# Attention of a prompt: the product of probabilities and values as three 16-bit matmuls

### What does this kernel compute?

```python
def _masked_softmax(s, mask):
    s = jnp.where(mask, s, NEG_BIG)
    m = jnp.max(s, -1, keepdims=True)
    e = jnp.where(mask, jnp.exp(s - m), 0.0)
    return e / jnp.maximum(jnp.sum(e, -1, keepdims=True), 1e-30)

def _attend(q, k, v, mask):
    s = jnp.einsum('...tgrd,...sgd->...tgrs', q, k).astype(jnp.float32) * HEAD_DIM ** -0.5
    p = _masked_softmax(s, mask[..., :, None, None, :])
    return jnp.einsum('...tgrs,...sgd->...tgrd', p.astype(v.dtype), v)
...
    o = gates[..., 0:1] * o_c + gates[..., 1:2] * o_s + gates[..., 2:3] * o_w
```

### Which lines change?

The probabilities go to a float32 staging buffer, of which there are two, used by the key tiles in turn. ScalarE copies them from there into a bf16 tensor `p_hi`, and GpSimd subtracts that from the staged probabilities, into a second bf16 tensor `p_lo`. The values are split by GpSimd once for each group, into fp16 `v_hi` and bf16 `v_lo`. `attend` makes three 16-bit matmuls for each block, `p_hi v_hi`, `p_hi v_lo` and `p_lo v_hi`, and waits for `prob_lo` in place of `exp_done`. GpSimd's addition of a head's output comes after the subtractions of the next head. The rest of the edit places buffers in memory that the probabilities held.

```diff
--- before.py
+++ after.py
...
@@ -1214,15 +1214,20 @@
     LAST = KVH * GRP - 1
     with ExitStack() as own:
         sb = lambda n, s, t=F32: core.sb(n, s, t, own)
-        vg = sb("v_group", [P, 4, 2, VD])
-        kcc = sb("kc_split", [P, KVH * 32], F16)
-        kc2 = sb("kc_upper", [P, KVH * 32], F16)
         vcz = sb("vc_by_tile", [P, KVH, 4, DH])
         mc, sc = sb("max_cmp", [P, U]), sb("sum_cmp", [P, U])
-        nident = sb("neg_ident", [P, P], BF16)
         keys2 = sb("keys_and_ones", [P, 2, SEQ], F16)
         mx = sb("row_max", [P, 2, 4, P], BF16)
-        pT = space.rearrange("p (y j t) -> p y j t", y=2, j=4)
+        ROW0 = (0, 1024, 1792, 2304, 2560)
+        row = lambda x, j: x[:, ROW0[j]:ROW0[j + 1]].rearrange("p (y t) -> p y t", y=2)
+        p_hi, p_lo = (space[:, k * 1280:(k + 1) * 1280].bitcast(BF16) for k in range(2))
+        stage_even = sb("prob_stage", [P, 2, SEQ])
+        staged = lambda j: (space[:, 2560:3328].rearrange("p (y t) -> p y t", y=2) if j % 2 else stage_even
+                            )[:, :, 0:SEQ - j * P]
+        v_hi = space[:, 3328:3588].bitcast(F16).rearrange("p (j y d) -> p j y d", j=4, y=2)
+        v_lo = space[:, 3588:3848].bitcast(BF16).rearrange("p (j y d) -> p j y d", j=4, y=2)
+        kcc, kc2 = space[:, 3848:3912].bitcast(F16), space[:, 3912:3976].bitcast(F16)
+        nident = space[:, 3976:4040].bitcast(BF16)
         coef = sb("coef", [P, 2, 4])
 
         part = at.qkv[:, 0:4, KS:VS].rearrange("p i (u y d) -> p u y i d", u=2, y=2)
@@ -1331,12 +1336,14 @@
 
                 def attend(n):
                     for i in range(4):
-                        pe.wait_ge(exp_done, 4 * n + i + 1)
+                        pe.wait_ge(prob_lo, 4 * n + i + 1)
                         for y in range(2):
+                            out = ps[:, OUTB + y, i * VD:(i + 1) * VD]
                             for j in range(i + 1):
-                                last = pe.matmul(ps[:, OUTB + y, i * VD:(i + 1) * VD],
-                                                 pT[:, y, j, i * P:(i + 1) * P], vg[:, j, y, :],
-                                                 start=(j == 0), stop=(j == i))
+                                hi, lo = (row(x, j)[:, y, (i - j) * P:(i - j + 1) * P] for x in (p_hi, p_lo))
+                                pe.matmul(out, hi, v_hi[:, j, y, :], start=(j == 0), stop=False)
+                                pe.matmul(out, hi, v_lo[:, j, y, :], start=False, stop=False)
+                                last = pe.matmul(out, lo, v_hi[:, j, y, :], start=False, stop=(j == i))
                     last.then_inc(attended, 1)
 
                 row_scores(0, 0)
@@ -1384,7 +1391,7 @@
                         pe.wait_ge(cmp_step, 3)
                         pe.wait_ge(s.vc_moved, 1)
                     if hh == 0:
-                        pe.wait_ge(v_staged, 2 * g + 2)
+                        pe.wait_ge(v_staged, 4 * g + 4)
                     attend(n)
                     if n < LAST:
                         turn_shifts(n + 1)
@@ -1422,10 +1429,13 @@
                 def expo(n, j):
                     act.wait_ge(keys_scored, 4 * n + j + 1)
 
+                    act.wait_ge(prob_lo, since(4 * n + j - 1))
+                    b = (j % 2) * 2
+                    act.activation(staged(j), ps[:, b:b + 2, j * P:SEQ], ACT.Exp, scale=SCALE
+                                   ).then_inc(exp_done, 1)
+                    act.wait_ge(exp_done, 4 * n + j + 1)
                     act.wait_ge(attended, since(n))
-                    b = (j % 2) * 2
-                    act.activation(pT[:, :, j, j * P:SEQ], ps[:, b:b + 2, j * P:SEQ], ACT.Exp, scale=SCALE
-                                   ).then_inc(exp_done, 1)
+                    act.copy(row(p_hi, j), staged(j)).then_inc(prob_hi, 1)
 
                 def exp_of_cmp(g):
                     act.wait_ge(cmp_step, 5 * g + 3)
@@ -1603,24 +1613,40 @@
                 pool.tensor_copy(keys2[0:DH, :, :], kk[0:DH, :, 0, :]).then_inc(keys2_set, 1)
                 pool.wait_ge(keys2_set, 3)
                 pool.memset(vcz[:, :, :, :], 0.0).then_inc(vc_cleared, 1)
-                pool.memset(vg[:, :, :, DH:VD], 1.0).then_inc(core.sig("ones_set"), 1)
-                for g in range(KVH):
-                    if g:
-                        pool.wait_ge(attended, 4 * g)
+                pool.memset(v_hi[:, :, :, DH:VD], 1.0).then_inc(core.sig("ones_set"), 1)
+                pool.memset(v_lo[:, :, :, DH:VD], 0.0).then_inc(core.sig("ones_set"), 1)
+
+                def split_values(g):
+                    pool.wait_ge(attended, 4 * g)
                     for y in range(2):
                         v = at.qkv[:, 0:4, g * DH + (VS, VW)[y]:(g + 1) * DH + (VS, VW)[y]]
-                        pool.tensor_copy(vg[:, :, y, 0:DH], v).then_inc(v_staged, 1)
-                    for hh in range(4):
-                        n = 4 * g + hh
-                        if hh == 3 and g + 1 < KVH:
-                            pool.wait_ge(keys_scored, 16 * (g + 1))
-                            pool.tensor_copy(keys2[0:DH, :, :], kk[0:DH, :, g + 1, :]).then_inc(keys2_set, 1)
-                        pool.wait_ge(out_set, 2 * g + 2)
-                        pool.wait_ge(parts_taken, n + 1)
-                        for y in range(2):
-                            o = out_group(g)[:, :, hh * DH:(hh + 1) * DH]
-                            pool.wait_ge(parts_added, since(2 * n + y))
-                            pool.tensor_tensor(o, o, part[:, hh % 2, y, :, :], ALU.add).then_inc(parts_added, 1)
+                        pool.tensor_copy(v_hi[:, :, y, 0:DH], v).then_inc(v_staged, 1)
+                        pool.wait_ge(v_staged, 4 * g + 2 * y + 1)
+                        pool.tensor_tensor(v_lo[:, :, y, 0:DH], v, v_hi[:, :, y, 0:DH], ALU.subtract
+                                           ).then_inc(v_staged, 1)
+
+                def add_parts(n):
+                    g, hh = n // GRP, n % GRP
+                    pool.wait_ge(out_set, 2 * g + 2)
+                    pool.wait_ge(parts_taken, n + 1)
+                    for y in range(2):
+                        o = out_group(g)[:, :, hh * DH:(hh + 1) * DH]
+                        pool.wait_ge(parts_added, since(2 * n + y))
+                        pool.tensor_tensor(o, o, part[:, hh % 2, y, :, :], ALU.add).then_inc(parts_added, 1)
+                for n in range(LAST + 1):
+                    g, hh = n // GRP, n % GRP
+                    if hh == 0:
+                        split_values(g)
+                    for j in range(4):
+                        pool.wait_ge(prob_hi, 4 * n + j + 1)
+                        pool.tensor_tensor(row(p_lo, j), staged(j), row(p_hi, j), ALU.subtract
+                                           ).then_inc(prob_lo, 1)
+                    if hh == 3 and g + 1 < KVH:
+                        pool.wait_ge(keys_scored, 16 * (g + 1))
+                        pool.tensor_copy(keys2[0:DH, :, :], kk[0:DH, :, g + 1, :]).then_inc(keys2_set, 1)
+                    if n:
+                        add_parts(n - 1)
+                add_parts(LAST)
                 cast_lo(core, pool, 1, -1, 0, core.starts[1])
 
 
```

More of the change, by code:

```diff
@@ L1197, in attention @@
     ps = core.ps
-    names = ("vc_cleared", "keys_cleared", "v_staged", "kc_hi", "kc_lo", "vc_staged", "vc_turned",
+    names = ("prob_hi", "prob_lo", "vc_cleared", "keys_cleared", "v_staged", "kc_hi", "kc_lo", "vc_staged", "vc_turned",
              "vc_by_tile", "cmp_scored", "cmp_step", "cmp_recip", "exp_cmp", "cmp_turned", "cmp_moved", "cmp_out",
@@ L1201, in attention @@
              "parts_taken", "parts_added", "out_turned", "out_hi", "out_lo", "tables_set")
-    (vc_cleared, keys_cleared, v_staged, kc_hi, kc_lo, vc_staged, vc_turned, vc_by_tile, cmp_scored, cmp_step,
+    (prob_hi, prob_lo, vc_cleared, keys_cleared, v_staged, kc_hi, kc_lo, vc_staged, vc_turned, vc_by_tile, cmp_scored, cmp_step,
      cmp_recip, exp_cmp, cmp_turned, cmp_moved, cmp_out, out_set, scored, maxed, shift_turned, shift_moved,
```

### Where does the old version spend its time?

The page is one execution under the profiler, slowest core; times in us unless marked ns, Lnnn a source line. Parts: engine busy times, 40 slices in busy tenths (PEclk is TensorE's granted clock), DMA queues, the critical chain, the costliest instruction groups (busy, mean ns, idle before and its releaser), DMA issues. The chain is left out here.

```text
span 1648.1 us, 33467 instructions
## 1 busy us (share of the span) xinstructions
PE 1536.0 (93%) x13268; PEld 1251.8 (76%) x13268; DVE 764.8 (46%) x1282; ACT 588.7 (36%) x1064; POOL 612.3 (37%) x484
## 2 busy tenths in 40 slices
PE   5999987999997899999999979999897999999997
PEld 5888655777776678888888858878585888888886
DVE  3432575555644665344432360454446644443224
ACT  4232452333343443333322243444334433333121
POOL 1542221111114275555643243322234655455330
PEclk9999997999998999999999999999899999999999
DMA  5641807222224213333342123433131333334311
GB/s 164 155 125 55 215 1 255 77 87 69 77 66 128 65 50 105 94 96 96 115 116 84 48 51 90 141 106 111 54 89 40 109 95 89 102 103 119 89 41 55
DMA packets 222904, 157.64 MB, mean 96 GB/s; under 512 B 8714, under 2 KB 217258, under 8 KB 222466
## 3 DMA queue, kind: packets, MB, share of 16 engines
q1 hardware_dynamic: 220172, 148.34, 30.6%
q0 software_dynamic: 2624, 7.79, 2.0%
HBM read 145.41 MB, written 19.02 MB: 100 GB/s over the span
## 5 line engine op out<-in xcount | busy, mean ns | idle before, releaser
L283 POOL TENSOR_TENSOR wlo<-wst,whi 128x1024 bf16<-128x1024 f32 (+1 forms) x180 | 416.9, 2319 | 452.9 <-ACT whi L272 452.8
L299 PE MATMUL ps<-hhi,whi 128*128 128x272 f16 x1742 | 487.2, 280 | 8.7 <-PEq L185 8.7
L301 PE MATMUL ps<-hhi,wlo 128*128 128x272 f16 x1742 | 487.1, 280 | 0.0
L300 PE MATMUL ps<-hlo,whi 128*128 128x272 bf16 x1742 | 487.1, 280 | 0.0
L272 ACT CAST whi<-wst 128x1024 f16<-128x1024 f32 (+1 forms) x180 | 196.9, 1103 | 189.2 <-PE ps L301 171.2
L299 PEld LDWEIGHTS ps<-hhi,whi 128*128 128x128 f16 x1742 | 170.8, 98 | 42.7 <-issue 9.9
L299 PE MATMUL ps<-g_hi,whi 128*128 128x272 f16 x704 | 196.4, 279 | 0.0
L300 PE MATMUL ps<-g_lo,whi 128*128 128x272 bf16 x704 | 196.4, 279 | 0.0
L301 PE MATMUL ps<-g_hi,wlo 128*128 128x272 f16 x704 | 196.4, 279 | 0.0
L300 PEld LDWEIGHTS ps<-hlo,whi 128*128 128x128 f16 x1742 | 170.8, 98 | 33.5
L301 PEld LDWEIGHTS ps<-hhi,wlo 128*128 128x128 bf16 x1742 | 170.8, 98 | 31.7
(11 more groups left out here) (427 smaller groups left out, 2513.5 us busy)
## 6 DMA issues: line engine op xcount, KB each, us to landing
wst<-in_ffn_w_up SPq DMA_DIRECT2D x88, 512.0 KB, 3.9
wst<-in_ffn_w_down SPq DMA_DIRECT2D x32, 704.0 KB, 4.6
wst<-in_gla_w_in SPq DMA_DIRECT2D x24, 512.0 KB, 3.8
wst<-in_nsa_w_in SPq DMA_DIRECT2D x20, 512.0 KB, 5.2
out_win_s<-in_state_win_kv SPq DMA_DIRECT2D x8, 1016.0 KB, 17.0
chunks_then_keys<-in_cache_nsa_kv POOLq DMA_DIRECT2D x16, 256.0 KB, 3.8
wst<-in_cache_nsa_kv SPq DMA_DIRECT2D x32, 128.0 KB, 2.2
wst<-in_state_win_kv SPq DMA_DIRECT2D x8, 512.0 KB, 4.2
```

The source lines that it names most:

```text
L283: pool.tensor_tensor(core.wlo[:, k, 0:w], core.wst[:, k, 0:w], core.whi[:, k, 0:w], ALU.subtract).then_inc(core.w_lo, 1)
L299: pe.matmul(out, a_hi, b_hi, start=start and j == 0, stop=False)
L300: pe.matmul(out, a_hi, b_lo, start=False, stop=False)
L301: last = pe.matmul(out, a_lo, b_hi, start=False, stop=stop and j == n - 1)
```

### How fast was the old version?

| | before |
|---|---|
| median of 3 runs | 1648.94 us (1647.62 to 1650.94) |
| the profiled execution | 1649.77 us |
| its span in the profile | 1648.1 us |
| TensorE busy | 1536.0 us (93%) |
| VectorE busy | 764.8 us (46%) |
| ScalarE busy | 588.7 us (36%) |
| GpSimd busy | 612.3 us (37%) |
| exponentials of the prompt's attention, first to last start | 261.2 to 488.6 us |

### What did the forecast say?

TensorE was taken to bound the stage, busy 28.91 of 30 us. Per head 2.7 us saved less about 0.9 of waits leaves 1.8, times 16 heads 29 us: 1620 us predicted, range 1605 to 1638.

### What happened to the run time?

The edit saved 0.55% of the run time.

The changed kernel takes 1640.24 us (median of 5 runs, 1639.46 to 1641.54) against 1648.94 us before (five runs by now, 1647.30 to 1650.94), a ratio of 0.9945 with a 95% interval of 0.9931 to 0.996. It is faster by 8.7 us, where 29 were forecast, and it lies above the forecast range of 1605 to 1638 us.

What follows compares the result with a forecast made beforehand.

Steps and rivals of the forecast that it cites:

- what the forecast had counted as waits: In each head, 0.7 to 1.2 us of TensorE's 2.7 us saving come back as waits, on average about 0.9.
- both engines have room for that: ScalarE's casts (2.6 us a head) and GpSimd's subtractions (5.4) fit, with 10.59 and 4.42 us busy in 30.
- the sum: Per head, 2.7 us leave TensorE and about 0.9 return as waits; 1.8 us times 16 heads leaves 29 us.
- TensorE's saving: Values' product: 60 16-bit matmuls at 33 ns, 2.0 us, replace 4.66 us a head; 2.7 us a head removed.
- The chain of exponential, cast and subtraction: In each head, third exponential ends about 5 us after the first's start, last subtraction about 8; about 0.9 us returns.
- The way to the other side: Subtractions, casts and semaphores in a row take over 15 us a head, idle TensorE loses clock: 1657 us; slower, chance 0.07.
- its second half: In the changed stage, an idle TensorE loses clock; no separate size given.

### Why the forecast had the direction right and the size wrong

**The main cause of the outcome.** The change takes 2.8 us of work a head from TensorE, 42 us in 15 heads, and those heads got 12.8 us shorter (212.3 us after 225.1). GpSimd's new subtractions take 26 us back: with these left out, the 15 heads took 186.1 us and the kernel 1613.4. About 15 of the 26 are what the forecast had counted as waits. The other 11, and with them most of what the forecast missed in the heads, came back through VectorE, which the subtractions hold. Two VectorE operations on 16 numbers a partition, with all operands in SBUF, went from 175 and 186 ns to 1343 and 1011 ns in the mean: the long ones end when the GpSimd subtraction beside them ends. The row maxima behind them come late, TensorE waits up to 3.1 us in the first head of each group, and its clock is at half for 3.4 to 6.8 us. Those heads grew from 16.1 us to between 16.6 and 17.6. With only these 16 sums moved to the accumulation memory, the operations took 182 and 185 ns, those heads 13.1 to 13.2 us, the 15 heads 201.3 us, and the kernel 1623.4 us instead of 1640.2 (5.6 of these 17 us lie outside the heads and are not explained). Put alone into the kernel before, subtractions that nobody waits for made it slower by 18.4 us, and with the same move of the sums by 6.5 us.

The Trainium skill, "SBUF — State Buffer", section "Who interferes with whom", states the rule: VectorE's second pair of SBUF ports is GpSimd's only one; an operation of VectorE in a mode that uses both pairs, or one with two SBUF inputs while the GpSimd operation reads SBUF, excludes the GpSimd operation for the whole instruction, and the one that starts second waits. The trace agrees: a hold of up to 1.73 us for a 0.18 us operation, none of the reduction beside it (674 and 673 ns before and after), none with the sums in the accumulation memory, and in the other direction 1.12 instead of 0.67 us for a GpSimd subtraction beside a VectorE product.

**The step that failed: "both engines have room for that".** The forecast read GpSimd's 4.42 us of busy time in 30 as free capacity, priced the subtractions only as links of a chain, and put what GpSimd's busy time does to another engine at nothing, without a reason. GpSimd did have room for itself (20.15 us in 30 afterwards). It is VectorE that paid, an engine which the sum does not contain at all, and in the first head of each group small operations in SBUF stand in front of what TensorE needs. The runs showed 11.0 us for this in 15 heads, and the kernel 16.8 us faster once the sums were moved.

The trace of the kernel before had a sign of it. A scalar operation on 2 numbers a partition took 631 to 639 ns in each of its eight times, and ended each time with one of GpSimd's output additions, as here at 324.1 us. In the changed kernel, where these additions come at another time, it mostly takes 146 ns:

```profile
L1868 DVE TENSOR_SCALAR s_coef<-s_sums 128x2 f32<-128x2 f32 x7 | 4.4, 635 | 0.0
```

```profile
323.45 0.64 DVE L1868 TENSOR_SCALAR s_coef<-s_sums 128x2 f32<-128x2 f32 x1
323.34 0.73 POOL L1623 TENSOR_TENSOR qkv<-qkv 128x256 f32<-128x256 f32 x1 [8.68 <-issue]
```

**TensorE's saving: right.** The forecast put 60 matmuls at 33 ns each, 2.0 us a head; they follow each other at 30 ns and take 1.83 us. 2.8 us a head were saved where 2.7 were forecast.

**The chain of exponential, cast and subtraction: right.** Forecast was the end of the third exponential about 5 us after the start of the first and of the last subtraction about 8; measured 5.0 and 7.65. The chain was to give back 0.9 us a head. With the sums moved, 15 heads took 201.3 us, 1.0 a head more than without the subtractions, and 1.6 a head less than before, where 1.8 was forecast. Some luck is in this average: in the fourth head of each group 1.0 us of the loss is another hold, two copies within SBUF that GpSimd makes 1.0 us longer. There is luck, too, in that kernel's 1623.4 us, 3 us from the forecast 1620, because of the 5.6 us outside the heads. A third staging buffer, which takes the third exponential out of the chain, brought 0.5 to 0.9 us a head in three heads of four, and the kernel to 1629.4 us. The average hid how unequal the heads are: the fourth of each group gained 0.1 us, the third 1.9.

**The way to the other side: did not come, though its second half did.** The forecast feared that the chain would take over 15 us a head and that an idle TensorE would lose clock. The heads took 14.2 us on average, and only the first of the groups took over 15, because of VectorE. The clock was lost, at waits that came from VectorE: its mean over 180 us of the stage was 0.96 instead of 1.00, and 1.00 again with the sums moved.

### What carries over to other kernels?

Before work is put on an idle GpSimd, look at what VectorE does at that time: here its copies, scalar operations and two-input operations whose operands all lie in SBUF took until the GpSimd instruction under way ended, however small they were, and a long GpSimd instruction made a long wait. Such a hold shows in the profile as busy time of VectorE, not as idle time: compare the mean of the same small operation before and after. A small operand in the accumulation memory avoided the hold; moving 16 numbers was worth 17 us here, of which 11 can be traced to the heads, more than the whole gain of the change. And an engine at 96% that is relieved keeps the gain only as far as the engines that feed it keep up: waits of about 3 us also cost half the clock for 3 to 7 us.

### What did the runs show of the hardware that was not expected?

- In the product, 16-bit matmuls of 65 columns, each with a weight load of 128x128, follow each other at 30 ns, 60 in 1.83 us; the float32 form took 233 ns a block, two and a half times the three 16-bit matmuls together.
- Which small VectorE operations were held: scalar operations on 16 SBUF numbers (175 to 1343 ns in the mean), a product of two SBUF operands (186 to 1011 ns), copies within SBUF (179 to 509 ns for 64x64). A reciprocal in SBUF (253 ns before and after), a reduction (674 and 673 ns), and a two-input operation that reads one operand from the accumulation memory (692 and 691 ns for 128x512) were not.
- Idle subtractions in a kernel that TensorE bounds made it 18 us slower, and its runs spread over 24 us (1660.94 to 1684.96), where the kernel before spread over 6. The two quicker runs had a mean granted clock of 0.966 and 0.968, the two longer ones 0.959 and 0.956. In the profiled one of 1678.21 us the clock fell for 17.1 us at a time after waits of about 2.5 us; after one more such wait it did not fall. What decides this is not shown, nor why the clock came back after 3.4 to 6.8 us in the changed kernel.
